# Who scales the prompt's exponentials by the reciprocal of their sum: ScalarE or VectorE

### What is the reference?

```python
def sparse_attend(q, k_sel, v_sel, valid):
    ...
    s = jnp.einsum('bqgrd,bqkgd->bqgrk', qg, k_sel).astype(jnp.float32) * (HEAD_DIM ** -0.5)
    s = jnp.where(valid[:, :, None, None, :], s, -jnp.inf)
    p = jax.nn.softmax(s, axis=-1).astype(v_sel.dtype)
    o = jnp.einsum('bqgrk,bqkgd->bqgrd', p, v_sel)
    return o.reshape(B, Tq, C_DIM)
```

### Which lines change?

VectorE keeps the four reciprocals of a block and marks `prompt_shares` after the second and the fourth. The eight multiplications of a block (128 x 128 or 128 x 256 each) are activations with a scale on ScalarE: those of the heads 0 to 3 behind the last exponential of the block, those of the heads 4 to 7 behind the relu of the next step, ahead of `prompt_turned`.

```diff
@@ -1487,6 +1487,13 @@
                                accum_out=stat[:, 16 + hd:17 + hd]).then_inc(*ac.up("act_step"))
                         ac.mark("prompt_exp")
 
+                def prompt_scaled(blk_, *cs):
+                    eng.wait_ge(*ac.after("prompt_shares"))
+                    for c4 in cs:
+                        for hd in (2 * c4, 2 * c4 + 1):
+                            a(pr[:, hd, 0:seen_keys[blk_]], pr[:, hd, 0:seen_keys[blk_]], ACT.Copy, scale=stat[:, 32 + hd:33 + hd]).then_inc(*ac.up("act_step"))
+                        ac.mark("prompt_probs")
+
                 def prompt_turned(blk_):
                     for c4 in range(4):
                         a(prT[:, 4 * c4:4 * c4 + 4:2 - blk_, :], chunk4(take())[:, 0:4:2 - blk_, :], ACT.Copy).then_inc(*ac.up("bankA_free"))
@@ -1502,10 +1509,13 @@
                         tile = TILES[TILE_AT.index(i)]
                         rwkv_inputs(tile, tile + 1)
                     if i in (4, 6):
+                        prompt_scaled(i // 2 - 2, 2, 3)
                         prompt_turned(i // 2 - 2)
                     if 2 <= i < 6:
                         prompt_exps(i // 2 - 1, *PAIRS[i % 2 * 2])
                         prompt_exps(i // 2 - 1, *PAIRS[i % 2 * 2 + 1])
+                    if i in (3, 5):
+                        prompt_scaled(i // 2 - 1, 0, 1)
                 eng.wait_ge(*ac.after("rl_read", 2))
 
                 def keys_in(grp, kb):
@@ -2013,10 +2023,8 @@
                         if c4 % 2 == 0:
                             eng.wait_ge(*ve.after("prompt_exp", 4))
                         nc.vector.reciprocal(stat[:, 32 + 2 * c4:34 + 2 * c4], stat[:, 16 + 2 * c4:18 + 2 * c4]).then_inc(*ve.up("dve_step"))
-                        eng.wait_ge(*ve.own())
-                        for hd in (2 * c4, 2 * c4 + 1):
-                            ts(pr[:, hd, 0:seen_keys[i]], pr[:, hd, 0:seen_keys[i]], stat[:, 32 + hd:33 + hd], None, ALU.mult).then_inc(*ve.up("dve_step"))
-                        ve.mark("prompt_probs")
+                        if c4 % 2:
+                            ve.mark("prompt_shares")
 
                 def prompt_out(i):
                     for c4 in range(4):
```

### What did one profiled run look like?

The page is one execution under the profiler, slowest core; times in us unless marked ns, Lnnn a source line. Parts: engine busy times, 40 slices in busy tenths (PEclk is TensorE's granted clock), DMA queues, the critical chain, the costliest instruction groups (busy, mean ns, idle before and its releaser), DMA issues.

```text
span 2220.0 us, 37911 instructions
## 1 busy us (share of the span) xinstructions
PE 2120.1 (95%) x14968; PEld 1842.1 (83%) x14968; DVE 1366.2 (62%) x2194; ACT 803.4 (36%) x1155; POOL 242.3 (11%) x412
## 2 busy tenths in 40 slices
PE   7999998889999999999999999988899999999998
PEld 7999996335787899999999999843457878999998
DVE  6665578875442656665666655888655336576645
ACT  4334444233220334333543345441322214343333
POOL 1000003534000000000010000145330000000000
PEclk9999999999996999999999999999999979999999
DMA  7445544557301344455445455436562014445452
GB/s 266 170 169 182 176 140 129 156 172 211 123 20 41 114 171 157 167 170 172 153 165 193 161 183 178 143 107 188 171 194 95 21 60 142 163 152 171 159 183 79
DMA packets 118307, 331.29 MB, mean 149 GB/s; under 512 B 18225, under 2 KB 75698, under 8 KB 88050
## 3 DMA queue, kind: packets, MB, share of 16 engines
q1 hardware_dynamic: 97314, 282.11, 37.3%
q0 software_dynamic: 17248, 41.69, 6.4%
q10 hardware_dynamic: 3568, 5.07, 0.6%
HBM read 323.73 MB, written 5.07 MB: 148 GB/s over the span
## 4 chain that ended last, share of the span: by engine, by line
PE 80%; DVE 12%; SPq 4%; ACT 2%; issue 2%; DMA 1%; ACTq 0%; DVEq 0%
PE bank L538 78%; SPq L436 3%; DVE ring_r L1776 2%; PE bank L541 1%; SPq L400 1%; ACT arena_r L1321 1%; DVE arena L2201 1%; DVE arena L1983 1%; DVE arena L1973 1%; DVE m L1981 1%; DVE rstd L1807 1%; DVE stat L2007 0%; DVE arena L2005 0%; DVE arena L2018 0%; DVE arena L2311 0%
## 5 line engine op out<-in xcount | busy, mean ns | idle before, releaser
L538 PE MATMUL bank<-arena_r 128*128 128x288 f32 x3920 | 969.8, 297 | 2.9 <-DVE h_r L1781 1.3
L538 PE MATMUL bank<-arena_r,ring_r 128*128 128x288 f32 x2928 | 864.2, 295 | 0.0
L538 PEld LDWEIGHTS bank<-arena_r 128*128 128x128 f32 x3920 | 682.9, 188 | 8.4 <-DVE h_r L1781 5.1
L1776 DVE TENSOR_TENSOR ring_r<-ring,arena_r 128x2048 fp32r<-128x2048 f32 x214 | 484.8, 2287 | 220.8 <-ACT arena_r L1321 220.3
L538 PEld LDWEIGHTS bank<-arena_r,ring_r 128*128 128x128 f32 x2928 | 549.3, 188 | 0.0
L1321 ACT ACTIVATE arena_r<-ring 128x2048 fp32r<-128x2048 f32 x214 | 406.8, 1908 | 282.0 <-PE bank L538 269.6
L538 PE MATMUL bank<-h_r,arena_r 128*128 128x288 f32 (+1 forms) x1296 | 383.7, 296 | 0.0
L538 PE MATMUL bank<-arena 128*128 128x128 f32 (+12 forms) x2288 | 271.0, 309 | 41.4 <-DVE arena L1999 7.7
L538 PEld LDWEIGHTS bank<-arena 128*128 128x128 f32 (+7 forms) x2288 | 203.5, 178 | 97.6 <-issue 36.2
L538 PE MATMUL bank<-tmp_r,arena_r 128*128 128x288 f32 x896 | 264.5, 295 | 0.0
L538 PEld LDWEIGHTS bank<-h_r,arena_r 128*128 128x128 f32 (+1 forms) x1296 | 243.4, 188 | 0.7
(11 more groups left out here) (320 smaller groups left out, 2075.7 us busy)
## 6 DMA issues: line engine op xcount, KB each, us to landing
ring<-in_w SPq DMA_DIRECT2D x230, 1024.0 KB, 4.9
ring<-in_v SPq DMA_DIRECT2D x128, 128.0 KB, 3.0
ring<-in_v POOLq DMA_DIRECT2D x128, 128.0 KB, 3.2
ring<-in_k POOLq DMA_DIRECT2D x80, 128.0 KB, 3.5
ring<-in_k SPq DMA_DIRECT2D x80, 128.0 KB, 3.5
arena<-in_k SPq DMA_DIRECT2D x48, 128.0 KB, 3.7
arena<-in_k POOLq DMA_DIRECT2D x48, 128.0 KB, 3.6
arena<-in_ki POOLq DMA_DIRECT2D x80, 32.0 KB, 2.0
```

What stands on the lines that cost most here:

```text
L538: state["last"] = nc.tensor.matmul(out, lhsT, rhs, start=start, stop=stop, skip_group_check=True)
L1776: tt(as_r(w_), w_, as_r(slab_r[:, m_ % ROUNDED, :]).bitcast(F32), ALU.subtract).then_inc(*ve.up("dve_step"))
```

### How long did it take before?

| | |
|---|---|
| Median of 3 executions | 2221.96 us (2218.9 to 2225.17) |
| The profiled execution, its own time | 2221.69 us |
| Its span in the profile | 2220.0 us |
| PE (matmuls) busy | 2120.1 us (95%) |
| VectorE (DVE) busy | 1366.2 us (62%) |
| ScalarE (ACT) busy | 803.4 us (36%) |
| Mean granted clock of PE | 0.971 |
| Chain that ended last, by engine | PE 80%, DVE 12%, SPq 4%, ACT 2% |

### What happened to the run time?

Run time stayed within half a per cent, down by 0.27%.

| | before | after |
|---|---|---|
| Median of 13 executions each | 2222.76 us (2218.9 to 2225.17) | 2215.5 us (2210.83 to 2219.66) |
| Ratio to before, 95% interval | | 0.9973 (0.9966 to 0.9980) |
| The profiled execution, its own time | 2221.69 us | 2217.42 us |
| Its span | 2220.0 us | 2215.8 us |

The ratio is 6.0 us less, with an interval of 4.4 to 7.6 us. This text goes by the ratio. The first part of the page after (busy us, share of the span, instructions) shows the moved work: VectorE (DVE) is busy 8.3 us less with 32 instructions fewer, ScalarE (ACT) 9.2 us more with 32 more. PE's work is the same.

The account below looks back on a forecast made before the run. PE, busy 95% of the span, was taken to wait in each layer on VectorE's prompt softmax. 1.1 + 1.6 - 0.2 = 2.5 us a layer, 5 us in two layers, gave 2217 us, range 2212 to 2222.

Parts of the forecast that it names:

- PE waits for VectorE in this stage, so what VectorE saves moves all that follows: Prompt softmax, each layer: PE stands 3.7 us until VectorE drains the index bank; VectorE's saving should move all that follows.
- Block 0: 1.1 us: Block 0, each layer: index copy 1.2 us sooner, near 386.7; next scores about 390.6 against 391.75; about 1.1 us remain.
- Block 1: 1.6 us more: Block 1, each layer: last exponential to index copy falls from 2.0 us to about 0.4, saving 1.6 us more.
- ScalarE costs perhaps 0.2 us behind the index copy: Block 1: ScalarE's scalings end near 402.2, in time for the third and fourth transposition groups, costing perhaps 0.2 us.
- Little of it will be lost behind the stage: Behind the stage: key reads and VectorE's long top-k start earlier by the same amount, so little is lost.
- Slower if ScalarE becomes the new chain: Rival: with 0.5 us scalings, transpositions, copies and relu queue behind ScalarE; 1 us lost a layer, 2224 us; slower by over 0.3%: 0.05.

### Why was the prediction right?

The kernel took 6.0 us less (ratio 0.9973, interval 0.9966 to 0.9980): 2215.5 us where 2217 was forecast, in the range of 2212 to 2222. The main cause is the time that VectorE's eight multiplications for each block stood on the chain of the prompt attention, for two blocks in each of two layers. With VectorE given the same multiplications again on unused memory, and the real scaling left on ScalarE, the kernel took 2221.49 us against 2221.46 before (ratio 1.0000, interval 0.9991 to 1.0009): the whole gain was gone.

"The stage" is below the part of a layer from the first index copy (VectorE's copy of the index sums out of their bank, of which each layer has four) to the last addition ahead of the key reads. "On the clock of before" means that 0.99 us is taken off a time of the changed kernel's first layer, as its execution came to the stage that much later.

**"PE waits for VectorE in this stage, so what VectorE saves moves all that follows."** Right. Before, PE stood 3.7 us until VectorE had drained the index bank; after, 2.0 us. The GpSimd queue that reads the cached keys waited 14.42 us for PE instead of 15.50. What waits behind the index copy are the sixteen transpositions of block 1, all four groups of them, and not four transpositions as the forecast has it; that changes nothing in its sum. From the first index copy to the closing addition the stage took 31.77 us in both layers before, and 29.68 and 29.30 after.

**"Block 0: 1.1 us."** The mechanism was right and the size a little too large. The stretch from the first index copy to block 1's first addition went from 11.46 to 10.64 and 10.50 us: 0.82 and 0.96 us. VectorE's second index copy came at 386.74 on the clock of before (386.7 was forecast), 1.19 us sooner. ScalarE's last scaling ended at 390.26, which is 389.27 on the clock of before (389.4 or later was forecast). The scores began at 389.69 on that clock, 0.9 us sooner than the 390.6 of the forecast, and the addition followed 1.24 us behind their begin, at 390.93. So the forecast took the time of the scores for that of the addition, put the scores too late, and the two misses cancelled but for 0.3 us: that the size came near is in part luck. At the addition VectorE waited 0.40 us for PE. Without the scalings on ScalarE that wait was gone. With only this block's scaling moved, the kernel took 2.0 us less than before (0.0 to 4.0), and the stretch was 1.05 and 0.98 us shorter.

**"Block 1: 1.6 us more."** Right: from block 1's first addition to the third index copy 9.63 and 9.62 us became 7.98 and 8.04. With only this block's scaling moved the kernel took 4.2 us less (2.2 to 6.2), and that stretch shrank by 1.58 and 1.64 us. The index copy started 0.39 us after the last exponential's end; about 0.4 was forecast.

**"ScalarE costs perhaps 0.2 us behind the index copy."** The stretch from the third index copy to the closing addition grew by 0.38 us in the first layer and 0.07 in the second. ScalarE ended its scalings at 402.30 on the clock of before, near the 402.2 of the forecast, but that figure does not follow from the forecast's own terms: eight scalings of 0.49 us and a relu of 0.57 behind an exponential that ends 1.1 us sooner, at 398.25, give 402.7. "In time" was missed by a little: PE waited 0.34 us for the fifth scaling in the first layer, and its weight load 0.30 in the second, after a wait of 2.04 us for VectorE. The difference between the layers is not settled: with block 0 alone scaled on ScalarE the same stretch, without any scaling of ScalarE in it, was 1.2 us longer than before in the second layer, at a lower granted clock of PE. ScalarE's bill as a whole, measured by leaving the scalings out, is 0.66 and 0.55 us a layer in single executions. The forecast had put it at 0.3 (0.1 in block 0, 0.2 in block 1), so this term was too small by about half.

**"Little of it will be lost behind the stage."** The two profiled executions bear this out: the changed kernel came to the first stage 0.99 us late, its lead was 1.10 us at the end of it, 1.81 at the start of the second, 4.28 at its end and 4.2 at the end of the span. The 0.99 us lost ahead of the first stage and the 0.71 gained between the stages fell on work that the change does not touch; their cause is not known.

**"Slower if ScalarE becomes the new chain."** It did not, but it ended two waits: 0.40 us of VectorE's in block 0 (through PE, which had to transpose first) and the 0.34 and 0.30 us of PE's in block 1. The slack that it had shows in the wait for VectorE ahead of block 1's first exponential. Before and after the change:

```profile
393.40 0.51 ACT L1486 ACTIVATE arena<-arena,stat 128x256 f32<-128x256 f32 x1 [4.58 <-DVE stat L2009]
```

```profile
393.57 0.51 ACT L1486 ACTIVATE arena<-arena,stat 128x256 f32<-128x256 f32 x1 [2.24 <-DVE stat L2019]
```

The sum of the stage is 2.09 + 2.47 = 4.56 us, for a forecast of 5 and a measured 6.0 with an interval that begins at 4.4. With block 1 alone moved it was 3.27 us in the stages (31.77 - 30.20 and 31.77 - 30.07) and 4.2 us in the times. The 1.4 us between 4.56 and 6.0 may be scatter, or come with PE's clock. The two profiled executions had the same mean granted clock, 0.971, and their spans are 4.2 us apart, close to the stages. Over all executions the mean was 0.971 in the 13 of the changed kernel and 0.968 in 30 of the kernel before, which were timed apart from the 13; among these 30 an execution with 0.001 more took 0.8 us less on average. An estimate from these figures puts about 2 us on the clock, enough for the 1.4. Whether the change raised the clock is not shown: without any scaling the mean was only 0.969, and the kernel took 6.7 us less. That stays open.

The Trainium skill, page "VectorE: DVE Perf Modes", section "The TRN2 errata — SBUF-src ops pay a fixed extra latency per instruction", gives ScalarE 224 cycles and one per element from SBUF to SBUF at 1.2 GHz. An estimate worked out from that page is 0.29 us for a scaling of 128 columns and 0.40 us for one of 256. The trace agrees in the time from start to start: four scalings of 0.39 us each ended after 1.26 us, so one starts every (1.26 - 0.39) / 3 = 0.29 us; four of 0.50 us ended after 1.69 us, so one every 0.40 us.

### What carries over to other kernels?

An engine that is busy 62% of a span can still be the whole chain in one stage: look for the stage in which another engine's longest wait ends on it, and count what the moved work does between two landmarks of that chain, not in busy time (8.3 us of VectorE's busy time went, and 4.6 us of the stages). When work moves to an engine with slack, follow it in that engine's own order up to the next hand-over; here its late finish was paid only where the other engine had to wait for the result of that finish. A cheap proof of such a cause is to give the freed engine the same work back on unused memory: if the gain is its time, it vanishes, as it did here to within 2 us.

### What did the runs show of the hardware?

Whoever compares single profiles at 1 us has to look at PE's clock first. In the kernel in which VectorE repeats the multiplications on unused memory, PE stood idle for 2.06 us (until 397.48) and again for 2.47 us ahead of the last transpositions. Its rows by stretch, first layer, show the clock (columns: stretch, length, busy time and count of PE, PE's weight loads, VectorE, ScalarE and GpSimd, granted clock of PE, DMA share, GB/s):

```profile
396.00:401.00 5.00, 3.07 (x14) 1.29 (x14) 4.69 (x14) 4.36 (x16) 1.57 (x3) 0.68 0.22 62
401.00:406.00 5.00, 2.99 (x15) 2.69 (x16) 4.73 (x17) 3.87 (x10) 0.00 (x0) 0.50 0.01 3
406.00:412.00 6.00, 6.00 (x40) 2.84 (x40) 1.88 (x6) 2.23 (x5) 0.00 (x0) 0.83 0.00 0
```

0.50 is the lower of the two levels, 1.2 GHz. In steps of half a microsecond the clock fell right behind the first of the two waits, and it stayed at 0.50 up to 408.0:

```profile
397.50:398.00 0.50, 0.50 (x1) 0.11 (x2) 0.50 (x1) 0.50 (x2) 0.14 (x1) 0.84 0.38 103
398.00:398.50 0.50, 0.50 (x2) 0.00 (x0) 0.47 (x2) 0.50 (x4) 0.49 (x1) 0.50 0.21 56
```

In the execution of before PE had a wait of the same 2.06 us at this place and the clock stayed at 1.00; it fell behind the 3.7 us wait, with PE at the transpositions again:

```profile
402.50:403.00 0.50, 0.50 (x8) 0.42 (x5) 0.47 (x5) 0.00 (x0) 0.00 (x0) 1.00 0.00 0
403.00:403.50 0.50, 0.50 (x7) 0.50 (x6) 0.46 (x3) 0.22 (x1) 0.00 (x0) 0.82 0.15 33
```

The sixteen transpositions took 3.68 us in the first of these executions and 3.02 us in the one of before (first layer), and in the first execution the stretch from the third index copy to the end of the stage took 11.41 us in the first layer and 10.68 in the second, of one and the same code. Over the kernels of this study it took 10.52 to 11.87 us. The Trainium skill, page "TensorE: Matmul & The Clock Gate", section "Part 1: The HAM clock gate", describes the throttled state as the default one, which activity releases. The trace agrees in the direction: both falls came behind a wait of PE, and the clock rose again after 408.0, when PE had been at work without a pause since 403.01. But waits of like length ended with and without a fall, so a single profile's clock does not follow from its waits alone.

VectorE's scalings were cheaper than ScalarE's: a pair of 128 columns took 0.48 us and one of 256 columns 0.62 us, where four on ScalarE took 1.26 and 1.69 us. Two pairs of the kernel before:

```profile
385.64 0.48 DVE L2018 TENSOR_SCALAR arena<-arena,stat 128x128 f32<-128x128 f32 x2
...
399.28 0.62 DVE L2018 TENSOR_SCALAR arena<-arena,stat 128x256 f32<-128x256 f32 x2
```

So each scaling cost more where it was moved to, and the move still paid.
